# Alternating the PSUM bank of streamed sums of squares in an eight-core encoder layer

### Which function is being tuned?

```python
u = rms_norm(h, norm_w) @ w_in
qa, ka, va, za, qb, kb, vb, zb = split(u)
qa = rope(rms_norm(qa)); ka = rope(rms_norm(ka))      # 8 query heads, 2 key heads
ya = global_attention(qa, ka, va) * silu(za)          # over all tokens
yb = window_attention(rms_norm(qb), rms_norm(kb), vb, rpb) * silu(zb)
y  = h + concat(ya, yb) @ w_out
```

### What was edited?

Batches of streamed tiles alternate between banks 3 and 6. Batch 0 stays in bank 2; tiles 4 to 7, 12 to 15 and so on go to bank 3, tiles 8 to 11, 16 to 19 and so on to bank 6. The count of batches read is kept for each bank by itself, and each entry waits for the last batch of its own bank: bp for bank 3, tr for bank 2, ssx for the bank of its batch. Before a batch in bank 6 TensorE waits until ScalarE has read all scores of the window attention (s_be), and before the first scores of the global attention until all batches are read (s_vs). No instruction that computes or loads anything is added or removed.

```diff
-                batch = dict(m=state["vs"], tag=tag, si=si, t=t, xs=[], bank=2 if t == 0 else 3)
+                batch = dict(m=state["vs"], tag=tag, si=si, t=t, xs=[], bank=2 if t == 0 else 3 if t % 8 == 4 else 6)
...
-    done = {"bs": 0, "bp": 0, "g4": 0, "tr": 0, "ve": 0, "vs": 0, "vs2": 0}
+    done = {"bs": 0, "bp": 0, "g4": 0, "tr": 0, "ve": 0, 2: 0, 3: 0, 6: 0}
...
         elif st == "bp":
-            it["ve_before"], it["vs_before"] = done["ve"], done["vs"]
+            it["ve_before"], it["vs_before"] = done["ve"], done[3]
             done["bp"] = it["i"] + 1
         elif st == "tr":
-            it["vs_before"] = done["vs2"]
+            it["vs_before"] = done[2]
             done["tr"] = it["n"] + 1
         elif st == "ssx":
-            it["tr_before"], it["bp_before"], it["ve_before"], it["vs_before"] = done["tr"], done["bp"], done["ve"], done["vs"]
+            it["tr_before"], it["bp_before"], it["ve_before"], it["vs_before"] = done["tr"], done["bp"], done["ve"], done[it["bank"]]
             if "px" in it:
                 done["ve"] = it["px"] + 1
             elif it is it["batch"]["xs"][-1]:
-                done["vs"] = it["batch"]["m"] + 1
-                if it["bank"] == 2:
-                    done["vs2"] = done["vs"]
+                done[it["bank"]] = it["batch"]["m"] + 1
...
                     if it["bank"] == 3 and it["bp_before"]:
                         wait(s_bf, it["bp_before"])
+                    if it["bank"] == 6:
+                        wait(s_be, NB[it["si"]])
...
                     if u == 0:
                         wait(s_be, NB[si])
+                        wait(s_vs, NM[si])
                         wait(s_tev, NG[si] - 3)
```

### Where does the old version spend its time?

The page is one execution under the profiler, slowest core; times in us unless marked ns, Lnnn a source line. Parts: engine busy times, 40 slices in busy tenths (PEclk is TensorE's granted clock), DMA queues, the critical chain, the costliest instruction groups (busy, mean ns, idle before and its releaser), DMA issues.

```text
span 2127.4 us, 46055 instructions; the slowest of 8 cores (2123.5 to 2127.4 us)
## 1 busy us (share of the span) xinstructions
PE 2038.5 (96%) x15354; PEld 1135.6 (53%) x15354; DVE 821.1 (39%) x2368; ACT 1326.3 (62%) x2518; POOL 591.7 (28%) x935
## 2 busy tenths in 40 slices
PE   6899999999999999999999999999999999999999
PEld 2354545454444456666666664445454545456644
DVE  3474737466666610000000011356353535622221
ACT  4353525367777689999999970056353646689700
POOL 4352424346777610000000001133232324600000
PEclk9999999999999999999999999999999999999999
DMA  9858474978888496111111018841414265330164
GB/s 148 156 127 147 118 145 104 198 141 160 162 160 159 96 199 132 21 31 31 21 31 31 12 45 226 242 125 54 109 59 104 68 134 117 83 120 2 45 180 134
DMA packets 64537, 232.72 MB, mean 109 GB/s; under 512 B 8008, under 2 KB 19536, under 8 KB 59472
## 3 DMA queue, kind: packets, MB, share of 16 engines
q0 software_dynamic: 27200, 119.58, 32.6%
q1 hardware_dynamic: 37104, 110.19, 17.7%
HBM read 288.98 MB, written 57.67 MB: 163 GB/s over the span
## 4 chain that ended last, share of the span: by engine, by line
PE 46%; ACT 26%; issue 12%; POOL 6%; DVE 5%; DMA 2%; ACTq 0%; another core or an unknown queue 0%; DVEq 0%; POOLq 0%; SPq 0%
PE ps L786 31%; ACT PT L1016 23%; PE ps L906 9%; POOL ST L1341 3%; POOL T L1365 2%; DVE KH L1113 2%; DMA y<-ysb 1%; PE ps L860 1%; PE ps L839 1%; PE ps L803 1%; DMA xTp<-xloc_p 1%; PE ps L875 1%; ACT JK L939 1%; DVE ps L1191 1%; PE ps L824 1%
## 5 line engine op out<-in xcount | busy, mean ns | idle before, releaser
L786 PE MATMUL ps<-W,xTp 128*128 128x512 bf16 x2832 | 645.8, 382 | 26.6 <-DVE W L1072 26.2
L1016 ACT ACTIVATE PT<-ps,negc 128x1536 bf16<-128x1536 f32 x448 | 633.0, 1562 | 8.9 <-PE ps L860 6.1
L786 PEld LDWEIGHTS ps<-W,xTp 128*128 128x128 bf16 x2832 | 269.7, 98 | 326.0 <-issue 37.6
L786 PE MATMUL ps<-W,xTs 128*128 128x512 bf16 x1920 | 431.6, 379 | 1.2 <-DVE ysb L1238 1.2
L939 ACT ACTIVATE JK<-ps 128x128 bf16<-128x128 f32 x594 | 160.0, 276 | 436.0 <-PE ps L786 425.2
L1341 POOL TENSOR_TENSOR ST<-ST,mhalf 128x2 f32<-128x2 f32 x297 | 213.3, 718 | 446.1 <-DVE ST L1098 444.4
L875 PEld LDWEIGHTS ps<-VAEp,PT 128*128 128x128 bf16 x4096 | 259.3, 97 | 91.6 <-issue 11.9
L875 PE MATMUL ps<-VAEp,PT 128*128 128x129 bf16 x4096 | 289.6, 220 | 4.6 <-issue 1.8
L786 PEld LDWEIGHTS ps<-W,xTs 128*128 128x128 bf16 x1920 | 182.6, 98 | 199.9 <-issue 1.7
L860 PE MATMUL ps<-QAp,KATp 128*128 128x512 bf16 x1024 | 277.3, 377 | 7.0 <-ACT PT L1016 5.5
L1213 DVE COPY OC<-ps 128x258 f32<-128x258 f32 x64 | 24.3, 421 | 530.3 <-PE ps L875 530.3
(11 more groups left out here) (120 smaller groups left out, 2118.4 us busy)
## 6 DMA issues: line engine op xcount, KB each, us to landing
xTp<-xseq_p POOLq DMA_DIRECT2D x65, 512.0 KB, 6.8
W<-wl POOLq DMA_DIRECT2D x52, 512.0 KB, 10.8
wbf<-W SPq DMA_DIRECT2D x12, 2048.0 KB, 9.0
W<-wbf SPq DMA_DIRECT2D x12, 2048.0 KB, 9.6
ores<-xres SPq DMA_DIRECT2D x64, 256.0 KB, 5.4
y<-ysb SPq DMA_DIRECT2D x64, 256.0 KB, 4.5
RK<-ropek SPq DMA_DIRECT2D x81, 128.0 KB, 3.6
xTs<-xseq_s POOLq DMA_DIRECT2D x16, 512.0 KB, 5.9
```

What stands on the lines that cost most here:

```text
L786: m = PE.matmul(ps[:, it["bank"], :], lhsT=XT[it["tag"]][:, it["slot"], c, :], rhs=w[:, c, :], start=(c == 0), stop=(c == 15))
L1016: ACTE.activation(out=PT[it["u"] % 3][:, 0:n], in_=ps[:, b:b + 3, :].rearrange("p a n -> p (a n)")[:, 0:n], func=ACT.Exp, bias=negc[:, 0:1 ...
```

### How long did it take before?

| | us |
|---|---|
| median of 3 runs | 2134.3 |
| runs | 2130.79, 2134.3, 2431.82 |
| the profiled execution, its own time | 2128.49 |
| span of its slowest core | 2127.4 |
| spans of the eight cores | 2123.5 to 2127.4 |
| TensorE busy | 2038.5 (96%) |
| ScalarE busy | 1326.3 (62%) |
| VectorE busy | 821.1 (39%) |
| GpSimd busy | 591.7 (28%) |

### What happened to the run time?

New time over old: 0.9978, so close to no change.

| | before | after |
|---|---|---|
| median of 11 runs each, us | 2131.08 | 2126.42 |
| profiled execution, us | 2128.49 | 2126.42 |
| spans of the eight cores, us | 2123.5 to 2127.4 | 2116.5 to 2125.4 |

The ratio of after to before is 0.9978, with a 95% interval of 0.9969 to 0.9988: 4.7 us less, between 2.6 and 6.6. By the bound of 2% this is no change; by the interval it is a small gain. The prediction had 5.0 us less, and 2127.6 us as the time. The times of some runs are far above all others (up to 2431.82 us, with either kernel); the ratios leave these out.

The account below looks back on a forecast made before the run. The loop of POOL and DVE was taken to set the pace of streaming with loads. 1.1 + 1.0 + 1.5 + 1.2 + 0.2 = 5.0 us off 2128.5 gave 2123.5, plus 4.1 carried to the runs: 2127.6, range 2116 to 2137.

Parts of the forecast that it names:

- The 13 waits with loads: PE's waits for EXS in p's streaming while tiles still load: removing them gains 1.1 us once, bounds 0 and 17.1.
- the two behind them in p: PE's two waits in p after the last load, where PE is the bound: 1.0 us gained, bounds 0 and 1.0.
- The lead: How far PE gets ahead before the transposes meet TOK's add: slack 1.22 less release 0.14, 1.1 us, gained once.
- Which wait comes next: Stage kva: transposes behind the sums of squares would wait for TOK instead of EXS, some 12 to 17 us in p.
- The stage kva of s: Two waits of 1.5 and 0.3 us: at most 1.2 and all 0.3 gained, together 1.5, between 0 and 1.8.
- bp: PE's two bp waits for a read in another bank: 1.2 us gained in p, 0.2 in s, bounds 0 and 2.1.
- all that follows is set off by PE: Step from bp to the stage kva: the stage starts earlier by bp's whole gain, 1.2 us in p, 0.2 in s.
- Added waits: PE's new waits before bank 6's first batch and the first global attention scores: cost nothing, covers over 20 and 11 us.
- loads: Tile loads issued by the loop on POOL, whose pace stays: the DMA share stays 0.88 at 160 GB/s.
- all waits count: Rival: all 22.0 us of removed PE waits are gained, giving 2110.6 us; chance 0.08.
- slower: Rival: pow on POOL meets DVE's add or u in all 52 ticks with loads, costing 16 us, 2143.7 us; chance 0.06.
- nothing moves: Rival: the lead is eaten at the stage ends and the earlier bp waits later, giving 2132.6 us; chance 0.14.

### Why the prediction held, and where it did not

*What bounds the stage: shown.* That POOL and DVE set the pace in the streaming of p was read from a pow without a bracket and from equal periods. The part with loads lasts 221.4 us with either kernel, and three kinds of run bear it out from different sides: 1.0 us more on POOL costs all of it, the load moved into a gap gives back nearly all idle time of PE, and removing a second wait of PE (the copy) gives 0.5 of 12 us.

*The 13 waits with loads and the two behind them in p: 2.1 us predicted, 1.8 measured.* The lead is 0.9 us for 1.1. The step took the release from VectorE to PE as 0.14 us; the transposes start 0.26 behind TOK, so of the slack of 1.22 us 0.96 can be used. In the tick of the copy the lead is (609.11 - 604.48) - (606.62 - 603.17) = 1.2 us. Behind the loads 1.0 us was taken in full, and there a wait for the copy of about 0.5 us has come in (722.17 in the profile after, [0.55 <-ACT KATp L997]). The parts add up to 1.4 to 1.7 us, beside the 1.8 of the medians.

*Which wait comes next: right in three ticks of four, wrong in the one with the large wait.* The step said that the transposes meet their own input, TOK, and looked at that slack alone. In ordinary ticks they do. In the tick behind RSS they wait for the copy of the transposes before them, which stands on ScalarE behind the values and RSS. That the sum stood all the same was luck: in the kernel before, this copy happened to leave the lead 1.2 us and TOK 1.0. Of the 12 to 17 us that were to show up for TOK only 0.3 did in this stage, and 12.8 for the copy. With the copy moved ahead TOK takes the place, with 12.3 us, and the stage gets 0.5 us shorter.

*PE's busy time per us, expected to be the same: it is not.* In the window from 499 to 716 us it is 202.1 us after and 199.8 before, with no more matmuls recorded (1348, 1360). The pace is the same too, so this is no work gained. PE's entries overlap less: the transposes and the matmuls behind them started 0.11 us apart (616.64 and 616.75) and now start up to 0.34 us apart (618.26 and 618.60), so the union of their times is longer.

*The stage kva of s: 1.5 predicted, 1.45 measured.* Of the 1.8 us of waits 0.4 are left. They too are for the copy (KATs, at 1827.62) and not for TOK, so this number is right in part by the same luck.

*bp: 1.4 us predicted, 0.9 measured.* The step "all that follows is set off by PE" failed: the transposes behind bp share bank 2 with the first batch. The diff shows this in the line that keeps their count, done[2], and I had noted it in the description of the kernel but not carried it into the sum. The price was 0.5 us.

*Added waits, loads: as predicted but for the DMA share.* No wait for s_be or s_vs appears ahead of lines 765 or 861. The rate of the loads stays (160 and 159 GB/s), but the share that was to stay at 0.88 is 0.97. T2 stays at 1.51 us in the loop. This agrees with what the prediction took from the Trainium skill, page "SBUF — State Buffer", section "Who interferes with whom". In the run with the load in the gap it takes 1.50 us beside tree, and 1.05 at 599.39, where tree starts only at 600.41.

*The total: 5.0 us predicted, 4.1 by the stages, 4.7 (2.6 to 6.6) by the ratio.* The predicted time, 2127.6 us, lies 1.2 over the measured 2126.42. That is closer than its parts: it carried 4.1 us over from the profiled execution to the runs, where the median of 11 runs before lies 2.6 above it (2131.08 - 2128.49). The rivals "all waits count" (22 us) and "slower" (11 us more) are out, and so is "nothing moves".

### What carries over to other kernels?

A wait at the busiest engine is worth its length only if what that engine waits for isn't on a cycle of its own. Measure the period of every engine over one round of the loop; where another engine's instructions follow one another without a wait for the busy one, and its period is the same, the wait is how the two are kept in step, and it will come back under another name. Then shorten the cycle: here the load moved into a gap of POOL's own chain gave 16 to 20 us with either kernel, and removing 22 us of waits of PE gave 4 to 5.

### What did the runs show of the hardware?

The share of busy time of the DMA engines isn't a measure of what room is left. In the window from 499 to 716 us it was 0.88 on the profiled core before and 0.97 after, with 160 and 159 GB/s; from 530 to 670 us it was 0.89 to 0.93 on the eight cores before and 0.94 to 1.02 after, at the same 159 to 161 GB/s, and 1.01 to 1.03 with the load in the gap, at 175 to 176 GB/s and with PE busy for all but 1.2 us of 140 at most.

With RSS made twice, PE's granted clock fell in some stretches. In this one it is 0.86 on average, after a wait of 1.89 us (windows of PE, then its timeline):

```profile
590.00:602.00 12.00, 10.06 (x64) 0.86 0.86 148
602.00:614.00 12.00, 11.33 (x77) 1.00 0.87 165
```

```profile
596.27 0.28 PE L804 MATMUL ps<-ident,TOK 128*128 128x128 bf16 x2 [1.89 <-ACT KATp L998]
596.40 5.29 PE L787 MATMUL ps<-W,xTp 128*128 128x512 bf16 x16
```

Sixteen matmuls took 5.29 us where they take 3.61 at the full clock of 2.4 GHz. From 596.4 to 599.8 us the granted clock is 0.50, its lower level of 1.2 GHz. The stage was set by POOL there, and the part with loads is as long as in theory, so PE's slack took this up. With the waits of 0.9 us of the changed kernel the clock stayed at 1.00 in this stage on all eight cores. With the waits of line 765 for EXS it fell for 3.4 us on one core of the kernel before (core 4, at 639.93) and on four of the run with the counts only. There the part with loads took 222.2 to 222.3 us and not 221.4: a pow had to wait for its input (0.75 us at 646.69 on core 4 of the kernel before), and part of PE's lost time came through.
